# Gathering expert rows through two rings of eight slots, a head in two halves

### Which function is being tuned?

```python
def peer(xn, w_pq, sub_keys1, sub_keys2, expert_u, expert_v):
    ...
    v1, i1 = lax.top_k(s1, PEER_TOPK)          # 16 of 128 keys, twice
    v2, i2 = lax.top_k(s2, PEER_TOPK)
    ...
    top_s, pos = lax.top_k(cand, PEER_TOPK)    # 16 of 256 pairs
    eidx = jnp.take_along_axis(cidx, pos, axis=-1)
    gate = jax.nn.softmax(top_s, axis=-1)
    ...
    def one(args):
        x_c, e_c, g_c = args
        u = expert_u[e_c]
        a = jnp.einsum('td,thkd->thk', x_c, u).astype(jnp.float32)
        w = (g_c * jax.nn.gelu(a, approximate=False)).astype(x_c.dtype)
        return jnp.einsum('thk,thkd->td', w, expert_v[e_c])
```

### What was edited?

The 16 slots become two rings: eight for U rows, eight for V rows. A head is worked in two halves of eight experts: U rows 0 to 7, V rows 0 to 7, U rows 8 to 15, V rows 8 to 15. A slot of the U ring is loaded again after its dot, a slot of the V ring after its V row has been used. Within the eight V rows of a half, even ones go to TensorE and odd ones to VectorE; each engine still has eight V rows in a head. The gelu, the weights and the diagonals are made once per half, with diagonals for both halves kept. Routing of the next head is spread: its first and second key half after the dots of the first half, the rest after the dots of the second half.

```diff
 def gather(head, i, parity):
...
+                for half in range(2):
+                    group = 2 * head + half
+                    for v, table in enumerate((expert_u, expert_v)):
+                        if v == 0 and half == 0:
+                            hold(pool, routed, head + 1, passed)
+                        for j in range(RING_ROWS):
+                            k = RING_ROWS * v + j
+                            if not isinstance(head, int) or group:
+                                if v == 0:
+                                    hold(pool, dotted, (group - 1) * RING_ROWS + j + 1, passed)
+                                else:
+                                    hold(pool, added if j in DVE_SLOTS else combined,
+                                         (group - 1) * ON_PE + j // 2 + 1, passed)
+                            elif k in first_waits:
+                                semaphore, value = first_waits[k]
+                                hold(pool, semaphore, value, passed)
...
             def pair(i, t, last=False):
                 for parity in range(2):
                     head_no = 2 * i + parity
-                    dots(head_no, t)
-                    if last and parity:
+                    more = not (last and parity)
+                    dots(head_no, t, 0)
+                    if more:
+                        route_half(head_no + 1, 0)
+                    else:
                         dve.sem_clear(vec_route)
                         r.n = 0
-                        weights(head_no, parity)
-                        adds(head_no, t)
-                    else:
-                        route_half(head_no + 1, 0)
-                        weights(head_no, parity)
-                        route_rest(head_no + 1, 1 - parity)
-                        adds(head_no, t)
+                    weights(head_no, parity, 0)
+                    if more:
+                        route_half(head_no + 1, 1)
+                    adds(head_no, t, 0)
+                    dots(head_no, t, 1)
+                    if more:
+                        route_cands(head_no + 1)
+                    weights(head_no, parity, 1)
+                    if more:
+                        route_best(head_no + 1)
+                        route_ids(head_no + 1, 1 - parity)
+                    adds(head_no, t, 1)
...
             def combine(head, t, first=False, last=False):
 
-                for k in range(ON_PE):
-                    pe.wait_ge(rows_landed[k], 32 * head + 32)
-                    pe.wait_ge(diagonal, head * ON_PE + k + 1)
...
+                for half in range(2):
+                    group = 2 * head + half
+                    for n, j in enumerate(PE_SLOTS):
+                        begin, end = first and not half and not n, last and half and n == ON_PE - 1
+                        pe.wait_ge(rows_landed[RING_ROWS + j], 16 * (group + 1))
+                        pe.wait_ge(diagonal, group * ON_PE + n + 1)
```

More of the change, by code:

```diff
@@ L41 @@
 ROUTER_HEADS, TOPK, NKEYS = 8, 16, 128
-ON_PE = TOPK // 2
+RING_ROWS = 8
+ON_PE = RING_ROWS // 2
+PE_SLOTS, DVE_SLOTS = range(0, RING_ROWS, 2), range(1, RING_ROWS, 2)
 NCH = 512
@@ L248, in decoder_layer @@
         counts = sb("counts", [P, TOPK])
-        diag = sb("diag", [P, ON_PE, P])
+        diag = sb("diag", [P, 2 * ON_PE, P])
         bank = [ctx.enter_context(nc.psum_tensor(f"bank{n}", [P, NCH], F32)) for n in range(8)]
@@ L492, in gather @@
             def gather(head, i, parity):
[L495 to L510, removed]
+                for half in range(2):
[14 more added lines that the diff above has]
+                                hold(pool, semaphore, value, passed)
+                            at = RING_ROWS * half + j
+                            pool.indirect_dma_start(
+                                out=expert_rows[:, SLOTS[k], :], out_offset=None, in_=table[:, :],
+                                in_offset=bass.IndirectOffsetOnAxis(ap=expert_id[parity][:, at:at + 1], axis=0),
+                            ).then_inc(rows_landed[k], 16)
@@ L809, in gates, with gelu, diagonals @@
                                accum_out=gate_sum[parity][:, 0:1]).then_inc(gates_ready, 1)
[L811 to L819, removed]
-                for k in range(ON_PE):
-                    act.activation(diag[:, k, :], ident[:, :], ACT.Copy,
-                                   scale=weight[:, k:k + 1]).then_inc(diagonal, 1)
+            def gelu(head, half):
+                at = slice(RING_ROWS * half, RING_ROWS * (half + 1))
+                act.wait_ge(dotted, (2 * head + half + 1) * RING_ROWS)
+                act.activation(act_out[:, at], act_in[:, at], ACT.Gelu).then_inc(activated, 1)
+            def diagonals(head, half):
+                group = 2 * head + half
+                act.wait_ge(weighted, group + 1)
+                if not isinstance(head, int) or group > 1:
+                    act.wait_ge(combined, (group - 1) * ON_PE)
+                for n, k in enumerate(PE_SLOTS):
+                    act.activation(diag[:, ON_PE * half + n, :], ident[:, :], ACT.Copy,
+                                   scale=weight[:, RING_ROWS * half + k:RING_ROWS * half + k + 1]).then_inc(diagonal, 1)
             gates(0, 0)
@@ L830, in head_pair @@
                     head_no = 2 * i + parity
-                    gelu(head_no)
-                    diagonals(head_no)
+                    for half in range(2):
+                        gelu(head_no, half)
+                        diagonals(head_no, half)
                     gates(head_no + 1, 1 - parity)
@@ L851, in _ @@
                 head_pair(i)
-            gelu(heads - 2)
-            diagonals(heads - 2)
+            for half in range(2):
+                gelu(heads - 2, half)
+                diagonals(heads - 2, half)
             gates(heads - 1, 1)
-            gelu(heads - 1)
-            diagonals(heads - 1)
+            for half in range(2):
+                gelu(heads - 1, half)
+                diagonals(heads - 1, half)
             act.activation(root[:, N_OUT:N_OUT + 1], mean[:, N_OUT:N_OUT + 1], ACT.Sqrt)
@@ L1201, in route_ids @@
                 if not isinstance(head, int) or head >= 2:
-                    dve.wait_ge(combined, (head - 1) * ON_PE)
+                    dve.wait_ge(combined, (head - 1) * 2 * ON_PE)
                 r.mark(dve.tensor_scalar(neg_best[parity][:, :], best[:, 0:1], -1.0, None, ALU.mult))
@@ L1206, in route_ids @@
                 dve.sem_inc(routed, 1)
[L1208 to L1212, removed]
             def token_rows(t):
@@ L1227, in _ @@
                 step(kind, j)
[L1229 to L1254, removed]
+            def dots(head, t, half):
+                for j in range(RING_ROWS):
+                    dve.wait_ge(rows_landed[j], 16 * (2 * head + half + 1))
+                    dve.tensor_tensor_reduce(expert_rows[:, SLOTS[j], :], expert_rows[:, SLOTS[j], :], mt_rows[:, t, :], 1.0, 0.0,
+                                             ALU.mult, ALU.add,
+                                             act_in[:, RING_ROWS * half + j:RING_ROWS * half + j + 1]).then_inc(dotted, 1)
@@ new lines, in weights @@
+            def weights(head, parity, half):
+                group = 2 * head + half
+                at = slice(RING_ROWS * half, RING_ROWS * (half + 1))
+                if half == 0:
+                    dve.wait_ge(gates_ready, head + 1)
+                    r.link(dve.reciprocal(gate_inv[parity][:, :], gate_sum[parity][:, :]))
+                if not isinstance(head, int) or group > 1:
+                    dve.wait_ge(diagonal, (group - 1) * ON_PE)
+                dve.wait_ge(activated, group + 1)
+                dve.scalar_tensor_tensor(out=weight[:, at], in0=act_out[:, at], scalar=gate_inv[parity][:, 0:1],
+                                         in1=gate[parity][:, at], op0=ALU.mult, op1=ALU.mult).then_inc(weighted, 1)
@@ new lines, in adds @@
+            def adds(head, t, half):
+                group = 2 * head + half
+                dve.wait_ge(weighted, group + 1)
+                for n, j in enumerate(DVE_SLOTS):
+                    k = RING_ROWS * half + j
+                    dve.wait_ge(rows_landed[RING_ROWS + j], 16 * (group + 1))
+                    if not isinstance(head, int) or group or n:
+                        dve.wait_ge(added, group * ON_PE + n)
+                    dve.scalar_tensor_tensor(out=h[:, t, :], in0=expert_rows[:, SLOTS[RING_ROWS + j], :],
+                                             scalar=weight[:, k:k + 1], in1=h[:, t, :], op0=ALU.mult,
+                                             op1=ALU.add).then_inc(added, 1)
@@ L1258, in pair @@
                     head_no = 2 * i + parity
-                    dots(head_no, t)
-                    if last and parity:
+                    more = not (last and parity)
[3 more added lines that the diff above has]
+                    else:
                         dve.sem_clear(vec_route)
```

(29 more changed lines are left out.)

### Where does the old version spend its time?

One profiled execution on the slowest core, in us unless ns is written; L12 is line 12 of the kernel. 1 busy time (PEld: TensorE's weight loads), 2 busy tenths in 40 slices (PEclk: granted clock), 3 DMA queues, 4 the chain that ended last, 5 costly groups with the idle time before them and its releaser, 6 DMA issues.

```text
span 2155.0 us, 16726 instructions
## 1 busy us (share of the span) xinstructions
PE 1332.5 (62%) x5018; PEld 904.1 (42%) x5018; DVE 1529.7 (71%) x1892; ACT 514.1 (24%) x840; POOL 952.4 (44%) x569
## 2 busy tenths in 40 slices
PE   8999999889999999355135235225325225325315
PEld 6887788668887888322012012112102112112102
DVE  5546644666544556798887887787797887797795
ACT  6445444564533453111101101101101101101101
POOL 2005100200000000666876776776776676786781
PEclk9999999999999999777577567667667567667667
DMA  8664656305544556999999999999999999999997
GB/s 266 194 186 144 203 189 188 100 15 190 187 156 133 169 186 221 399 421 422 422 421 422 422 422 422 422 422 423 421 422 421 423 422 422 422 422 422 421 422 295
DMA packets 148972, 684.17 MB, mean 317 GB/s; under 512 B 12889, under 2 KB 15281, under 8 KB 82865
## 3 DMA queue, kind: packets, MB, share of 16 engines
q0 software_dynamic: 73728, 536.90, 59.9%
q1 hardware_dynamic: 74400, 144.22, 21.3%
q10 hardware_dynamic: 784, 2.30, 0.3%
HBM read 681.28 MB, written 2.10 MB: 317 GB/s over the span
## 4 chain that ended last, share of the span: by engine, by line
DMA 25%; PE 23%; POOL 13%; issue 11%; DVE 6%; ACT 1%; POOLq 0%; DVEq 0%; ACTq 0%; SPq 0%
DMA arena<-in_expert_v_dram,expert_id 15%; POOL arena L507 13%; DMA arena<-in_expert_u_dram,expert_id 9%; PE bank L1336 5%; PE bank L1334 5%; PE bank L1335 5%; PE bank L1553 5%; DVE arena L1233 3%; DVE h L1253 2%; PE bank L1387 1%; PE bank L1394 1%; PE bank L1405 1%; DMA arena<-in_w_pq_dram 1%; PE bank L1413 0%; ACT scr L844 0%
## 5 line engine op out<-in xcount | busy, mean ns | idle before, releaser
L1553 PE MATMUL bank<-arena,diag 128*128 128x512 f32 x1024 | 480.2, 633 | 772.5 <-ACT diag L821 772.5
L507 POOL DMA_INDIRECT arena<-in_expert_u_dram,expert_id x256 | 447.5, 1748 | 737.8 <-PE bank L1336 444.6
L1553 PEld LDWEIGHTS bank<-arena,diag 128*128 128x128 f32 x1024 | 207.3, 204 | 1044.8 <-ACT diag L821 595.6
L1233 DVE CUSTOM_DVE_ANT_0 arena<-arena,mt 128x2048 f32<-128x2048 f32 x256 | 583.3, 2291 | 39.7 <-DMA arena<-in_expert_u_dram,expert_id 38.7
L914 DVE TENSOR_TENSOR w_lo<-arena,w_hi 128x1024 fp32r<-128x1024 f32 (+1 forms) x266 | 341.6, 1288 | 310.1 <-ACT w_hi L573 308.8
L507 POOL DMA_INDIRECT arena<-in_expert_v_dram,expert_id x256 | 439.5, 1717 | 80.0 <-issue 77.4
L1253 DVE SCALAR_TENSOR_TENSOR h<-arena,h 128x2048 f32<-128x2048 f32 x128 | 301.1, 2352 | 175.3 <-DMA arena<-in_expert_v_dram,expert_id 162.4
L573 ACT CAST w_hi<-arena 128x1024 fp32r<-128x1024 f32 (+1 forms) x266 | 276.4, 1040 | 348.6 <-PE bank L1336 311.9
L1334 PE MATMUL bank<-w_hi,xt_a_hi 128*128 128x512 f32 (+1 forms) x808 | 315.6, 391 | 4.6 <-DVE w_lo L914 3.6
L1336 PE MATMUL bank<-w_hi,xt_a_lo 128*128 128x512 f32 (+1 forms) x808 | 312.6, 387 | 0.0
L1335 PE MATMUL bank<-w_lo,xt_a_hi 128*128 128x512 f32 (+1 forms) x808 | 312.4, 387 | 0.0
(11 more groups left out here) (171 smaller groups left out, 976.8 us busy)
## 6 DMA issues: line engine op xcount, KB each, us to landing
arena<-in_w_in_dram SPq DMA_DIRECT2D x56, 512.0 KB, 4.4
arena<-in_w_ck_dram SPq DMA_DIRECT2D x32, 512.0 KB, 4.9
arena<-in_w_cv_dram SPq DMA_DIRECT2D x32, 512.0 KB, 4.3
arena<-in_w_out_dram SPq DMA_DIRECT2D x32, 512.0 KB, 4.3
arena<-in_w_cq_dram SPq DMA_DIRECT2D x32, 512.0 KB, 4.1
arena<-in_w_co_dram SPq DMA_DIRECT2D x32, 512.0 KB, 3.8
arena<-in_w_pq_dram SPq DMA_DIRECT2D x32, 512.0 KB, 3.8
arena<-in_expert_u_dram,expert_id POOLq DMA_INDIRECT x256, 24.8
```

The lines of the kernel that those rows point to most:

```text
L507: pool.indirect_dma_start(out=expert_rows[:, SLOTS[k], :], out_offset=None, in_=table[:, :], in_offset=bass.IndirectOffsetOnAxis(ap=expert ...
L1233: dve.tensor_tensor_reduce(expert_rows[:, SLOTS[k], :], expert_rows[:, SLOTS[k], :], mt_rows[:, t, :], 1.0, 0.0, ALU.mult, ALU.add, act_in ...
L1553: ins = pe.matmul(bank[CHUNKS * t + c][:, :], diag[:, k, :], expert_rows[:, SLOTS[k], c * NCH:(c + 1) * NCH], start=(first and k == 0), st ...
```

### How fast was the old version?

| what | value |
|---|---|
| median of 3 runs | 2154.44 us |
| the profiled execution | 2156.88 us, span 2155.0 us |
| busy, share of span | TensorE 62%, VectorE 71%, ScalarE 24%, GpSimd 44% |
| row gathers (queue q0) | 73728 packets, 536.90 MB, 59.9% of 16 engines' span |
| moved in all | 684.17 MB, mean 317 GB/s |
| dots, L1233 | 256, 583.3 us busy, 2291 ns each |
| adds on VectorE, L1253 | 128, 301.1 us busy, 2352 ns each |
| matmuls of the V rows, L1553 | 480.2 us busy |

### Did it help?

The kernel needs nearly the same time, 0.23% more.

The changed kernel takes 2159.24 us (median of 8 runs, 2158.45 to 2162.62) against 2154.23 us (8 runs of the kernel before on the same chip): ratio 1.0023, 95% interval 1.0014 to 1.0032, so it is 5 us slower.

The account below looks back on a forecast made before the run. The prediction took the expert layer to be bound by row transfers at 422 GB/s: 2154.4 us + 0 for the stream + 0 to 1 for the end, predicted as 2154.5 us, range 2151.5 to 2159.0.

Parts of the forecast that it names:

- The end of the kernel: Behind the last landing: last V row still an add on VectorE, TensorE's four matmuls beside it; 0 to 1 us added.
- the reasoning on the queue: Expert layer: whether the queue of gathers ever runs dry; slots come free in time, needing 32 of 39.8 us.
- the tightest place: Each head's late part of routing, 6.2 us, moved behind the second half's dots; still early enough for the next gathers.
- The margin of 10 us: Each head: next experts known at about 69 us, V rows queued until 79.5 us, so 10 us left.
- The strongest way to slower: Routing's end to first byte over 10 us, queue dry once a head, 2 us in 15 heads: 2184 us; slower 0.12.
- One issue of about 1 to 2 us and its start: Between routing's end and the next head's first gather: all that the 10 us left must cover.

### Why was the prediction wrong?

**What was right.** The expert layer is bound by the row transfers at 422 GB/s, before and after; every stretch of 40 us but one has it, and that one has 361 GB/s. The end of the kernel keeps its length, 12.1 and 12.2 us from the start of the last add to the end of the span, and TensorE's last V row (2144.7 to 2148.4 us) is done inside that add, as said. The first half of the reasoning on the queue was right too: the prediction named the tightest place, the late routing moved behind the dots of the second half, and gave as the way to slower that the queue runs dry there.

**The margin of 10 us, in the middle of the stream.** It was worked out from VectorE keeping step with the landings: dots end 62 us after the head's first row, experts known at 69 us, V rows until 79.5 us. In head 8 the changed kernel's routing ends at 1572.4 to 1572.6 us and the last V row lands at 1584.1 us, 11.5 us later. That step holds, and no byte is missing there. It had less to spare than this looks: with one add put ahead of that head's late routing, which then ended 6.4 us ahead of the landing, 1.5 us of transfer were missing.

**The step that failed: the same margin taken for all heads, head 0 too.** The main cause of the 5 us is the four adds that stand ahead of the late routing in head 0. There VectorE does not start with the first landing. GpSimd gathers from 844.6 us on, and VectorE, busy with the layer before, starts its first dot at 883.65 us, when 14 gathers have been issued and the first rows lie ready. From there it does 16 dots (2.21 us apart, 35.4 us), four adds (9.7 us) and some 10 us of weights and routing, and has head 1's experts at 938.8 us; the stream falls away at about 938.5 us. The margin is -0.3 us, not 10 us. Before, no add stood ahead of the routing, and the experts were there at 929.9 us, 8.9 us earlier. In the changed kernel the DMA engines then move next to nothing for 4.4 us (938.5 to 942.9 us) and start again slowly, 5.8 us of transfer in all. With the late routing of head 0 alone moved ahead of the adds the kernel took 2155.06 us against 2154.46 us for the kernel before; the kernel before with four adds put ahead of head 0's last routing, and nothing else changed, took 2159.95 us; with the routing put off by four more adds the changed kernel took 2167.95 us. So the cause is shown from both sides and by its size.

**The strongest way to slower had the right event and the wrong reason.** It had the queue run dry once in each of 15 heads, 2184 us, because over 10 us would pass from routing's end to the first byte. That took 4.1 us. The queue ran dry in one head alone, because there the margin itself was gone.

**"One issue of about 1 to 2 us and its start".** From routing's end to the first bytes it took 4.1 us (938.8 to 942.9 us): 1.0 us until GpSimd starts, 2.45 us for the issue, and 0.7 us more. With VectorE held idle behind head 0's routing the issue took 0.94 us and the whole 2.6 us (937.3 to 939.9 us); that kernel took 2158.03 us, 2.8 us above the kernel before in the same comparison. The Trainium skill (SBUF — State Buffer, section SBUF: two separate sides) says that a VectorE instruction with two inputs in SBUF and a GpSimd instruction that reads SBUF shut each other out of a shared port, whichever starts first. The adds have two such inputs, and the gather's expert numbers (expert_id) lie in SBUF; 2.45 against 0.94 us agrees with that, though no run here shows that the port is the reason.

**GpSimd's waits for V slots did not count.** In head 0 it waits 6.33 us for TensorE's first V row; with the late routing of head 0 moved ahead of the adds 5.33 us of that wait were still there, and the kernel was as fast as before (2155.06 us).

**The range.** 2151.5 to 2159.0 us ended 0.2 us below the median measured. No term stood in it for the start of the stream, where rows are loaded ahead and VectorE is late.

### What carries over to other kernels?

- This kernel, bound by a stream, lost only where the stream stopped. In such a kernel, work out the margin of each producer of addresses for the first turn by itself: here the stream had a head start there, VectorE began with a backlog, and the margin of the steady turns says nothing about it.
- When a change spreads work that an issuer waits for, keep that work ahead of the rest in the first turn; here that takes moving one piece of one head, and the loss falls from 5.0 to 0.6 us.
- Count missing bytes by stretches before anything else: (full rate - rate) x stretch / full rate gave the loss of every kernel here to about 1 us, while the busy time of the dots (583 to 585 us) and of the adds (301 us) stayed the same in all of them.

### What was not expected of the hardware?

- A gather's issue on GpSimd takes 0.93 to 0.94 us when VectorE is idle, or does only small steps of routing, as it starts. Beside the dots and the adds, both of which read two operands of 128x2048 f32, it takes longer: in head 0 mostly 1.9 us beside the dots and 2.15 to 2.45 us beside the adds, once 2.88 us (940.26 us in the kernel before). Beside such operations in a row GpSimd gets one gather out per operation: with the 0.30 us between issues they come 2.21 us apart beside dots 2.21 us apart, and 2.46 us apart beside adds 2.46 us apart. The latter is as long as the transfer (2.485 us), so while the adds run a queue that has run dry does not fill again.
- The DMA engines do not run dry all at once: the rate falls over some 1.5 us. With routing put off by four more adds, the stream fell from 377 to 98 GB/s at 937.0 us, the last bytes moved until 938.5 us, and VectorE was released for that row, the last V row of head 0, at 938.99 us. So the queue began to run dry 2.0 us ahead of the landing that the waiting engine saw, but only 0.5 us lie between the last bytes and that engine's start. The Trainium skill (DMA: Bandwidth & Descriptors, section Anatomy of one DMA — SWDGE (gpsimd) path) puts a fixed part of about 2.0 us on such a DMA, most of it between the last byte and the signal; the 0.5 us measured here is far less than that. That kernel's table, with the DMA share and GB/s in the last two columns:

```profile
936.50:937.00 0.50, 0.50 (x2) 0.20 (x2) 0.50 (x1) 0.00 (x0) 0.00 (x0) 1.00 0.90 377
937.00:937.50 0.50, 0.50 (x2) 0.19 (x1) 0.50 (x1) 0.00 (x0) 0.00 (x0) 1.00 0.24 98
...
938.00:938.50 0.50, 0.50 (x3) 0.23 (x2) 0.50 (x1) 0.00 (x0) 0.00 (x0) 1.00 0.04 16
938.50:939.00 0.50, 0.50 (x3) 0.26 (x2) 0.10 (x2) 0.00 (x0) 0.00 (x0) 1.00 0.00 0
```
